# Five additions of the last norm's squares, moved from GpSimd to VectorE and into the last two down units

**Profiler page.** One profiled execution on the slowest core, in us unless ns is written; L12 is line 12 of the kernel. 1 busy time (PEld: TensorE's weight loads), 2 busy tenths in 40 slices (PEclk: granted clock), 3 DMA queues, 4 the chain that ended last, 5 costly groups with the idle time before them and its releaser, 6 DMA issues.

```text
span 2064.4 us, 35460 instructions
## 1 busy us (share of the span) xinstructions
PE 2006.8 (97%) x14076; PEld 1958.6 (95%) x14076; DVE 1186.2 (57%) x1811; ACT 893.7 (43%) x1617; POOL 783.7 (38%) x619
## 2 busy tenths in 40 slices
PE   8999999999999999999999999999999899999998
PEld 6999999999989999999999999999999799999998
DVE  7444665665664523777611435666667677777654
ACT  6454444445443234666512135343444544444531
POOL 0111111111111222222212135455554899999830
PEclk9999999999999999999999999999999999999999
DMA  8125344344344411111111233334344654444132
GB/s 295 44 81 183 126 148 166 100 162 144 100 169 147 138 50 62 48 45 47 34 50 41 73 124 108 132 126 163 131 156 163 225 163 156 148 144 146 64 132 84
DMA packets 99817, 248.52 MB, mean 120 GB/s; under 512 B 22827, under 2 KB 35479, under 8 KB 97571
## 3 DMA queue, kind: packets, MB, share of 16 engines
q1 hardware_dynamic: 99652, 246.25, 35.4%
HBM read 193.70 MB, written 54.87 MB: 120 GB/s over the span
## 4 chain that ended last, share of the span: by engine, by line
PE 80%; POOL 7%; DVE 5%; ACT 3%; DMA 3%; issue 2%; SPq 0%; POOLq 0%; ACTq 0%; DVEq 0%
PE ps L1819 27%; PE ps L1873 23%; PE ps L1231 22%; POOL dn_lo L2267 4%; PE ps L1310 2%; PE ps L1269 1%; DMA dn_raw<-w_ds 1%; DVE probs_bc L1090 1%; PE ps L1301 1%; DMA pe_dram<-pe_stage 1%; PE ps L1285 1%; POOL dn_raw L2285 1%; POOL dn_raw L2279 1%; PE ps L1900 1%; POOL dn_sum L2278 1%
## 5 line engine op out<-in xcount | busy, mean ns | idle before, releaser
L1231 PE MATMUL ps<-act_lo,w_hi 128*128 128x352 f32 x1056 | 351.5, 333 | 2.8 <-ACT pe_stage L313 2.5
L1231 PE MATMUL ps<-act_hi,w_lo 128*128 128x352 f32 x1056 | 340.2, 322 | 0.0
L1231 PE MATMUL ps<-act_hi,w_hi 128*128 128x352 f32 x1056 | 339.6, 322 | 0.0
L805 POOL TENSOR_TENSOR w_lo<-w_raw,w_hi 128x1024 fp32r<-128x1024 f32 (+1 forms) x44 | 104.8, 2382 | 578.8 <-ACT w_hi L831 578.8
L2249 POOL TENSOR_TENSOR w_lo<-w_raw,w_hi 128x1024 fp32r<-128x1024 f32 (+1 forms) x54 | 133.4, 2470 | 380.0 <-ACT w_hi L1935 380.0
L1231 PEld LDWEIGHTS ps<-act_lo,w_hi 128*128 128x128 f32 x1056 | 198.9, 188 | 5.6 <-ACT pe_stage L313 2.8
L1231 PEld LDWEIGHTS ps<-act_hi,w_hi 128*128 128x128 f32 x1056 | 199.7, 189 | 0.1
L1231 PEld LDWEIGHTS ps<-act_hi,w_lo 128*128 128x128 f32 x1056 | 198.8, 188 | 0.0
L1873 PE MATMUL ps<-op_lo,dn_hi 128*128 128x264 f32 x896 | 185.0, 288 | 13.9 <-POOL dn_lo L2267 6.9
L1873 PE MATMUL ps<-op_lo,up_hi 128*128 128x264 f32 x896 | 183.9, 287 | 5.2 <-issue 3.9
L2420 DVE TENSOR_TENSOR x_res<-x_res,ps 128x528 f32<-128x528 f32 x208 | 141.6, 699 | 76.4 <-PE ps L1873 75.3
(11 more groups left out here) (322 smaller groups left out, 4346.7 us busy)
## 6 DMA issues: line engine op xcount, KB each, us to landing
hid_raw<-hid_dram SPq DMA_DIRECT2D x56, 528.0 KB, 4.0
w_raw<-w_qkv SPq DMA_DIRECT2D x36, 512.0 KB, 4.9
hid_dram<-hid_stage SPq DMA_DIRECT2D x16, 1056.0 KB, 5.0
probs_bc<-probs_dram SPq DMA_DIRECT2D x8, 2048.0 KB, 9.2
up_raw<-w_us SPq DMA_DIRECT2D x32, 512.0 KB, 6.5
dn_raw<-w_ds SPq DMA_DIRECT2D x64, 256.0 KB, 3.9
hid_dram<-hid_stage SPq DMA_DIRECT2D x16, 792.0 KB, 3.5
kcache<-kc SPq DMA_DIRECT2D x16, 512.0 KB, 5.9
```

The lines of the kernel that those rows point to most:

```text
L805: pool.tensor_tensor(w_lo[:, b % 2, 0:nk], w_raw[:, b % 2, 0:nk], w_hi[:, b % 2, 0:nk].bitcast(F32), ALU.subtract).then_inc(S["wlo"], 1)
L1231: ins = pe.matmul(pj[c][:, 0:CH], w[:, b % 2, k], x[:, k, c * CH:(c + 1) * CH], start=k == 0 and x is act_lo, stop=k == KD - 1 and w is w_lo)
```

**Starting point.**

| what | value |
|---|---|
| median of three runs | 2065.71 us |
| profiled execution, its own time | 2066.15 us |
| span of its trace, first to last instruction | 2064.4 us |
| granted TensorE clock, mean | 0.994 of full speed |
| TensorE matmul (PE) busy | 2006.8 us, 97% |
| VectorE (DVE) busy | 1186.2 us, 57% |
| ScalarE (ACT) busy | 893.7 us, 43% |
| GpSimd (POOL) busy | 783.7 us, 38% |
| share of PE in the chain that ended last | 80% |

**Computes.**

```python
x = x + (jax.nn.sigmoid(ga) * a_out + jax.nn.sigmoid(gb) * b_out) @ w_o
x = x + jnp.square(jax.nn.relu(_rms_norm(x, g_mlp) @ w_up)) @ w_down
x = x + jax.nn.sigmoid(_rms_norm(x, g_ple) @ w_ple_gate) * (pe @ w_ple_in)

def _rms_norm(x, gain):
    y = x32 * lax.rsqrt(jnp.mean(x32 * x32, axis=-1, keepdims=True) + NORM_EPS)
    return (y * gain).astype(x.dtype)
```

**Change tried.** GpSimd's loop over squares 1 to 5 and its helper go. VectorE's helper of the same name, which the kernel already had for squares 6 and 7, is called for squares 1 to 5 as well: behind its work for strips (46, 2), (46, 5), (47, 2), (47, 5) and (47, 4) (NU is 48).

```diff
@@ gpsimd @@
-        def add_gate_squares(m):
-            pool.wait_ge(S["sqr"], KD + m + 1)
-            pool.wait_ge(S["ssq"], KD + m - 1)
-            pool.tensor_tensor(ssq3[:], ssq3[:], sq3[m][:], ALU.add).then_inc(S["ssq"], 1)
-
...
             split_lo(block["gt", 0])
-            for x in range(1, 6):
-                add_gate_squares(x)
@@ vector @@
+        squares_at = {(NU - 2, 2): 1, (NU - 2, 5): 2, (NU - 1, 2): 3, (NU - 1, 5): 4, (NU - 1, 4): 5}
+
         def feed():
...
                 if r > NU - NDP and m in (3, 4):
                     gate_lo(r - 1, (3, 4).index(m))
+                if (r, m) in squares_at:
+                    add_gate_squares(squares_at[r, m])
             for x in range(2):
                 gate_lo(NU - 1, x)
             for x in (KD - 2, KD - 1):
                 add_gate_squares(x)
```

**Forecast.** TensorE was taken to bound this stretch, waiting between strips only for PSUM places VectorE returns late. Costs of 1.26 to 1.95 plus 0.6 to 2.1, less 0.3, gave 2.8 us lost as likeliest: 2068.5 us, range 2066.0 to 2070.2.

**Effect.** Run time stayed within half a per cent, up by 0.20%.

The changed kernel took 2069.83 us, the median of 15 runs (2067.64 to 2072.86), and the kernel before, beside it, 2065.81 us (15 runs, 2064.15 to 2069.18). The ratio is 1.0020, with a 95% interval of 1.0012 to 1.0027: slower by about 4 us, and by 2.5 us at the least.

A forecast was written before the change was run, and what follows sets the result against it.

The forecast's parts named there:

- removing GpSimd's additions gains next to nothing: GpSimd's additions ended beside gate product 0, in time for the column sums, so removing them takes little off TensorE's path.
- Square 1: Between two residual additions before strip (46, 5), no slack: costs TensorE 1.26 us, up to 1.95 if waiting out GpSimd's 0.73.
- Square 3: Between two residual additions before strip (47, 5), 0.7 us slack: costs 0.6 us uncontended, about 2.1 waiting out gt_lo.
- Squares 2, 4 and 5: They fall into VectorE's idle time, or behind what gate product 0 waits for; no cost was counted.
- 0.3 us given back by the gate's low part: Before gate product 0, the low part takes about 1.3 us instead of 1.60, starting that product 0.3 us sooner.
- The sum: Over the whole stretch: 1.26 to 1.95, plus 0.6 to 2.1, less 0.3: 1.6 to 3.8 us lost, 2.8 likeliest.
- The chances: For the whole kernel: faster by over 0.2% 0.02, within 0.2% 0.88, slower by over 0.2% 0.10.
- The way to the other side: Ordering in PSUM leaves more slack than read, TensorE waits for neither square; with the low part's gain, 2065.3 us.

**Why the prediction was right.**

The main cause of the 4 us: VectorE adds squares 1 and 3 (squared tiles, whose sum the last norm needs) in front of additions to the residual that return PSUM places to TensorE, and TensorE stands still for them, 1.05 us before strip (46, 5), which is product 5 of down unit 46 with its 12 matmuls, and 2.17 us before strip (47, 5) of the last unit. (Gate product 0 is the first of the last step's products, and starts when unit 47 is added up.) With both squares moved to where VectorE was waiting anyway, all five additions still on VectorE, the kernel took 2065.4 us, a ratio of 0.9999 to before; in place, it took 2069.8. The larger wait is mostly not the addition itself: 1.60 of the 2.17 us went with an operation of GpSimd that square 3 had waited out.

**That removing GpSimd's additions gains next to nothing: right.** From gate product 0 to the end the trace after the change is 0.25 us shorter. GpSimd's 15.4 us of additions had run beside matmuls that did not wait for them.

**Square 1, forecast at 1.26 to 1.95 us: a little too much.** It cost 1.17 us. In a second trace of the changed kernel, which ran at the full clock, the first matmul of strip (46, 5) starts 1.46 us after the last pair of strip (46, 7) (1941.50 to 1942.96), and before the change it started 0.29 us after it, at 1941.79. The last pair in the trace before, by chance at the same time:

```profile
1941.50 0.41 PE L1873 MATMUL ps<-op_hi,dn_lo 128*128 128x264 f32 x2
```

The lower bound took the square's whole length, but VectorE starts its next addition 0.09 us before the square's 1.25 us are over, so the square puts it off by 1.16 us (1939.87 to 1941.03 in the first trace after). The upper bound supposed that VectorE would wait out a GpSimd operation. It was GpSimd that waited: its low part took 1.81 us instead of 0.73, and square 1 its plain 1.25. In these rows, whichever starts first runs through. With square 1 alone in its place the stretch from the first gate low part to gate product 0 was 0.89 us longer than before, which is this term less the gain below.

**Square 3, forecast at 0.6 us alone and 2.1 beside GpSimd: right as to the mechanism, and both figures somewhat low.** It took 2.86 us, and strip (47, 5) began 2.33 us later than in an unbroken row (2.57 us from start to start, 0.24 in the row). When GpSimd's gt_lo, the low part of gate product 0's weights, was held back until square 3 was added, the square took 1.25 us, the wait was 0.57 us, strip (47, 5) began 0.73 us later than in an unbroken row (0.97 from start to start), and the kernel took 2067.2 us, 2.6 us less than the changed kernel beside it. (The traces differ by 1.6 us in the stretch; the rest is within the intervals of the times.) The larger share of square 3's cost, 1.60 of 2.33 us, is thus not the addition but the operation of GpSimd that it waited out. What made both figures low is the place of strip (47, 5): the prediction put it at 1952.35 and counted 0.7 us of slack from 1951.65, where the addition that it waits for ended. The trace before the change has it at 1952.10, six pairs of matmuls ahead of strip (47, 3), so the slack was 0.45 us:

```profile
1952.10 0.41 PE L1873 MATMUL ps<-op_lo,dn_hi 128*128 128x264 f32 x2
...
1954.68 0.48 PE L1873 MATMUL ps<-op_lo,dn_hi 128*128 128x264 f32 x2 [0.94 <-issue]
```

The Trainium skill, "SBUF — State Buffer", section "Who interferes with whom", has the rule: a VectorE instruction with two inputs in SBUF and a GpSimd instruction that reads SBUF block each other, and the one that starts second waits for the other. The traces agree: 2.86 us beside gt_lo, 1.25 with gt_lo held back. The additions from PSUM, with one input in SBUF, took 0.70 us in either case.

**Squares 2, 4 and 5 free, and 0.3 us given back by the gate's low part: right.** No new wait follows those squares. The low part that VectorE makes last before gate product 0 took 1.31 us instead of 1.60, with GpSimd's additions no longer beside it, and gate product 0 waited 1.43 us instead of 1.72 wherever the clock was full.

**The sum, forecast at 1.6 to 3.8 us with 2.8 the likeliest.** In the trace of the changed kernel with a full clock it is 1.17 plus 2.33 less 0.29, that is 3.21, of 3.31 us by which the stretch from the first gate low part to gate product 0 had grown (22.73 to 26.04). Of the rest, 0.08 us is the slower start of strip (47, 5) after its wait. The times agree: 3.3 us over the before measured beside the runs to which that trace belongs, 4.0 us over before in the first measurement, and 2069.83 us in a range of 2066.0 to 2070.2. The likeliest loss was 0.5 us low because I took a middle of the contention where nearly the whole of gt_lo had to be waited out, and placed strip (47, 5) a quarter of a microsecond too late. Neither square's cost lay in its range (1.17 below the one, 2.33 above the other); the misses went opposite ways, and it is by luck that they left the sum in its bounds. The chances, 0.88 for a change within 0.2% and 0.10 for a slowdown beyond it, are not tested: the ratio, 1.0020 (1.0012 to 1.0027), stands on their border.

**What the sum did not have: the clock.** In one of two traces of the changed kernel, with waits equal to the hundredth, the granted clock fell to 0.50 (1.2 GHz) for 6.5 us soon after the 2.17 us wait, and the stretch was 28.21 us instead of 26.04: 2.17 us more. With square 3 alone in its place it fell for 2.66 us. It stayed at 1.00 in the trace with square 1 alone, in that with gt_lo held back, and in that in which 16 unused matmuls filled the second wait. All falls seen in this stretch are behind that wait, but one trace had the wait without the fall, and filling it left the median where it was (2069.77 us beside a before of 2066.73). What makes the clock fall is thus not shown. The granted clock averaged over each whole execution speaks against a fall in most of them: its mean was 0.9933 and 0.9934 in the 15 and the 11 runs of the changed kernel, and 0.9934 in the 11 runs with the wait filled. A fall like the traced one takes 0.0016 off that mean, by an estimate from its 6.5 us at half the clock in 2068. The argument holds only if filling the wait prevents the fall. The scatter of the runs says nothing: 2067.6 to 2072.9 us after is no wider than 2064.2 to 2069.2 before. What part the clock has in the difference between 3.3 and 4.0 us stays open; the intervals of the two measurements overlap.

**The way to the other side, 2065.3 us if TensorE waited for neither square: it did not come about,** but it is what the kernel does when the two squares stand elsewhere: 2065.4 us.

**What to carry to other kernels.**

An engine that is busy 57% of the time is not free wherever it waits. Look for the result that the bottleneck takes next from it and for the slack of that result: work of 1.25 us in front of an addition whose end lay 0.1 us ahead of the strip that needed it cost 1.17 us, and the same work two operations later cost 0.23 us, although it took 1.63 us there.

Price an operation on VectorE with both inputs in SBUF by what GpSimd runs at that moment: 1.25 us alone, 2.86 behind an operation that takes 2.4 us alone. Moving either of the two took the 1.60 us of contention away; with GpSimd's operation moved, TensorE still waited 0.57 us for the addition itself.

**What the runs showed of the hardware.**

The clock answered to the same wait in two ways. After waits of 1.05 and 2.17 us, it fell to 0.50 in one trace of the changed kernel and stayed at 1.00 in another, so two executions of one kernel may differ by 2.17 us there, and a single trace does not tell a loss that every execution has from one that some have. The Trainium skill, "TensorE: Matmul & The Clock Gate", section "Loop structure matters more than you think", says that VectorE's copying a result out of PSUM does not cost the matmuls their full clock; here TensorE had to wait for such a result, and in two of the three traces with the 2.17 us wait unfilled the clock fell behind it (in one of them without the wait of 1.05 us ahead of it).

The profile's releaser of the first wait is not its cause. The chain of waits after the change reads:

```profile
1938.16 1.77 POOL dn_raw L2280
1939.93 1.77 POOL dn_lo L2262
1941.71 0.12 issue
1941.83 10.47 PE ps L1873 x84
```

It names a low part of the weights that ended at 1941.70. But GpSimd's timeline has four more low parts behind that one, and they run in the order of the strips, one to a strip (6, 7, 5, 3, 4 of unit 47): counted back from the last, it belongs to strip (47, 6). The low part of strip (46, 5) itself was made ten microseconds earlier:

```profile
1931.05 0.74 POOL L2262 TENSOR_TENSOR dn_lo<-dn_sum,dn_hi 128x256 fp32r<-128x256 f32 x1 [0.72 <-ACT dn_hi L2055]
```

What ended at the same moment was the addition to the residual behind square 1, the first of the pair at 1941.03, with a length of 0.70 us. The wait went with square 1 when only that was moved, and came back when only that was left. From 1860 us on, the chain after the change therefore has 4.4% on this line of GpSimd, and the chain before the change none, although GpSimd had less to do.
